# Low rank attention: turned parts transposed by pairs of heads, keys' turned parts beside zeros

## The diff under test

- The queries' turned parts are transposed two heads at a time (128 columns to 128 partitions): head 2p lands on partitions 0 to 63 of slot p, head 2p+1 on 64 to 127. The tile `qr` becomes 128 x 4 x 256.
- The keys' turned parts are transposed by pairs of heads too, both token halves of a block together. `kr` becomes 128 x 8 x 256; GpSimd fills it with zeros in an earlier layer, and DVE copies even heads to partitions 0 to 63 and odd heads to 64 to 127, so that the other half of each head's slot stays zero. A score product of the turned parts now spans 128 partitions.
- ScalarE instead of DVE places the plain keys (but for one of the four), and one small Exp is put ahead of the score units.
- TensorE's order: chunk 135 whole, then the first half of chunk 136, both ahead of the first key transposes; some transposes use other banks, and the output of chunk 136 goes to banks 2 and 3. DVE cuts chunk 136 ahead of scaling the keys.

Left out below: renamed events in calls of `add_and_gain_half`, which now wait for `("kr", 1)` in place of `("kr", 1, 1)`.

```diff
@@ -130,7 +130,7 @@
...
             if name == "kvb":
-                at[name, b] = ((0, 1), (2, 3), (2, 3), (0, 1))[b]
+                at[name, b] = ((0, 1), (2, 3), (2, 3), (2, 3))[b]
             turn += 1
@@ -362,9 +362,10 @@
...
         self.squares = [self.gB[:, G_FF0 % 2, col4(h)] for h in range(2)]
-        self.qr, self.kr = sb(A, [64, 8, T]), sb(A, [64, 8, T])
+        self.qr = sb(A, [128, 4, T])
         self.qraw = sb(A, [128, 2, 1536])
         self.knr = sb(A, [128, 2, D])
+        self.kr = sb(A, [128, 8, T])
         self.ro = self.tmpa[:, 1, :].rearrange("p (h d) -> p h d", h=2)
@@ -485,7 +486,7 @@
...
         else:
-            pairs = [(m.qn[:, n, hs], m.kn[:, n, 0:u.keys]), (m.qr[:, n, hs], m.kr[:, n, 0:u.keys])]
+            pairs = [(m.qn[:, n, hs], m.kn[:, n, 0:u.keys]), (m.qr[:, n // 2, hs], m.kr[:, n, 0:u.keys])]
         w = u.keys * u.sets
@@ -1121,10 +1122,15 @@
...
-    def turn_rope(tag, h, c, k=None):
-        w.wait_ge(*(after("turned", "q", h) if tag == "qr" else after("roped", "k", h, c)))
-        r3 = heads(m.ro[:, h, :], 64)
-        turn((tag, h, c), [r3[:, 4 * c + j, :] for j in range(4)], k)
+    def turn_rope_queries(h, k):
+
+        w.wait_ge(*after("turned", "q", h))
+        turn4(("qr", h), m.ro[:, h, :], 4, k)
+
+    def turn_rope_keys(c, k):
+        for h in range(2):
+            w.wait_ge(*after("roped", "k", h, c))
+        turn(("kr", c), [m.ro[:, h, (2 * c + j) * 128:(2 * c + j + 1) * 128] for h in range(2) for j in range(2)], k)
@@ -1145,25 +1151,22 @@
...
     gemm(133, low_q, ready_q)
-    turn_rope("qr", 0, 0, 6)
-    turn_rope("qr", 0, 1, 7)
+    turn_rope_queries(0, 6)
     gemm(134, low_k, ready_k)
-    turn_rope("qr", 1, 0, 4)
-    turn_rope("qr", 1, 1, 5)
-    turn_query_2(0, 0, 6)
-    gemm(135, low_q, ready_q, (0,))
-    turn_query_2(1, 0, 7)
+    turn_rope_queries(1, 4)
+    turn_query_2(0, 0, 7)
+    gemm(135, low_q, ready_q)
+    turn_query_2(1, 0, 6)
+    gemm(136, low_k, ready_k, (0,))
     turn_keys_2(0, 0, 4)
-    turn_rope("kr", 0, 0, 5)
-    gemm(135, low_q, ready_q, (1,))
-    turn_keys_2(1, 0, 2)
-    turn_rope("kr", 1, 0, 3)
+    turn_keys_2(1, 0, 5)
+    turn_rope_keys(0, 7)
...
         c = u.block
-        ready = [("off", "qr", u.h, c), ("off", "qn", u.h, c)]
-        for h in range(u.h + 1):
-            ready += [("off", "kn", h, c), ("off", "kr", h, c)]
+        w.wait_ge(*after("kr zeros"))
+        ready = [("off", "qr", u.h), ("off", "qn", u.h, c)]
+        ready += [("off", "kn", h, c) for h in range(u.h + 1)] + [("off", "kr", c)]
         scores(u, S_BANKS["mla"](u.i), *ready)
@@ -1186,8 +1189,8 @@
...
             turn_rows(MLA[i - 2], m.P2)
-        if i in (1, 2):
-            gemm(136, low_k, ready_k, (i - 1,))
+        if i == 1:
+            gemm(136, low_k, ready_k, (1,))
         elif i == 6:
@@ -1195,13 +1198,12 @@
...
         if i == 0:
-            turn_keys_2(0, 1, 4)
-            turn_rope("kr", 0, 1, 5)
-            turn_query_2(0, 1, 2)
+            turn_query_2(0, 1, 4)
+            turn_keys_2(0, 1, 5)
         elif i == 1:
-            turn_keys_2(1, 1, 3)
-            turn_query_2(1, 1, 4)
-            turn_rope("kr", 1, 1, 2)
+            turn_keys_2(1, 1, 4)
+            turn_query_2(1, 1, 0)
+            turn_rope_keys(1, 5)
         elif i in (4, 6, 8):
@@ -1768,23 +1770,27 @@
...
     cut(135)
-    for c in range(2):
-        place(("qr", 0, c), m.qr[:, 4 * c:4 * c + 4, half(0)], rows=64)
+    place(("qr", 0), m.qr[:, :, half(0)])
     for h in range(2):
         raw_heads("qb", 1, h, m.qraw[:, h, 512:1024], m.cols("ss", "qa", h), 4)
-    for c in range(2):
-        place(("qr", 1, c), m.qr[:, 4 * c:4 * c + 4, half(1)], rows=64)
+    place(("qr", 1), m.qr[:, :, half(1)])
     for h in range(2):
         raw_heads("kvb", 2, h, m.vv[:, h, 0:512], m.cols("ss", "kva", h), 0)
-    place(("qn", 0, 0), m.qn[:, 0:4, half(0)], m.cst("gqq"))
     cut(136)
-    place(("qn", 1, 0), m.qn[:, 0:4, half(1)], m.cst("gqq"))
+    for h in range(2):
+        place(("qn", h, 0), m.qn[:, 0:4, half(h)], m.cst("gqq"))
     for h in range(2):
...
     qsum = m.cols("qsum", n=32)
+    for h in range(2):
+        place(("kn", h, 0), m.kn[:, 0:4, half(h)], m.cst("gkk"))
+    raw_heads("kvb", 3, 0, m.vv[:, 0, 512:1024], m.cols("ss", "kva", 0), 0)
+    act(m.sqx[:, 320:321], m.half[:, 0:1], ACT.Exp)
     for i in range(9):
...
             place(("qn", i // 2, 1), m.qn[:, 4:8, half(i // 2)], m.cst("gqq"))
+            if i == 0:
+                place(("kn", 0, 1), m.kn[:, 4:8, half(0)], m.cst("gkk"))
         elif i == 5:
@@ -1792,8 +1798,8 @@
...
             exponents(u, m.P2, qsum[:, 16 + u.h * 8 + u.n[0]:16 + u.h * 8 + u.n[-1] + 1])
-        if i in (1, 2):
-            raw_heads("kvb", 3, i - 1, m.vv[:, i - 1, 512:1024], m.cols("ss", "kva", i - 1), 0)
+        if i == 1:
+            raw_heads("kvb", 3, 1, m.vv[:, 1, 512:1024], m.cols("ss", "kva", 1), 0)
         elif i == 6:
@@ -2378,15 +2384,6 @@
...
-    def place(key, dst, scale=None, rows=128):
-
-        w.wait_ge(*after("on", *key))
-        p = bank(*key)[0:rows, :].rearrange("p (k t) -> p k t", t=128)
-        if scale is None:
-            e.tensor_copy(dst, p).then_inc(*out(("off", *key)))
-        else:
-            e.tensor_scalar(dst, p, scale, None, ALU.mult).then_inc(*out(("off", *key)))
-
     def rope_queries(h):
@@ -2410,15 +2407,19 @@
...
         w.wait_ge(*after("turned", "k", h))
-        w.wait_ge(*after("on", "qr", h, 1))
+        w.wait_ge(*after("on", "qr", h))
         tt(heads(m.ro[:, h, c * 256:c * 256 + 256], 64), m.rk[:, h, :].unsqueeze(1).to_broadcast([128, 4, 64]),
...
-    def place_keys_2(h, c):
-        place(("kn", h, c), m.kn[:, 4 * c:4 * c + 4, half(h)], m.cst("gkk"))
-
-    def place_rope(h, c):
-        place(("kr", h, c), m.kr[:, 4 * c:4 * c + 4, half(h)], rows=64)
+    def place_rope(c):
+
+        w.wait_ge(*after("kr zeros"))
+        w.wait_ge(*after("on", "kr", c))
+        p = bank("kr", c).rearrange("p (h k t) -> p k h t", h=2, k=2)
+        for a in range(2):
+            rows = slice(64 * a, 64 * a + 64)
+            t = e.tensor_copy(m.kr[rows, 4 * c + a:4 * c + 4:2, :].rearrange("p k (h t) -> p k h t", h=2), p[rows])
+        t.then_inc(*out(("off", "kr", c)))
@@ -2447,23 +2448,23 @@
...
         head_sums("qb", 1, h, 4)
+    cut(136)
     for h in range(2):
...
         roped_keys(h, 0)
-    place_keys_2(0, 0)
-    place_rope(0, 0)
-    cut(136)
-    place_keys_2(1, 0)
-    place_rope(1, 0)
+    place_rope(0)
     for h in range(2):
         keys(h, 1)
+    for h in range(2):
         roped_keys(h, 1)
...
     for i in range(9):
-        if i in (1, 2):
-            place_keys_2(i - 1, 1)
-            place_rope(i - 1, 1)
+        if i == 2:
+            w.wait_ge(*after("on", "kn", 1, 1))
+            p = bank("kn", 1, 1).rearrange("p (k t) -> p k t", t=128)
+            e.tensor_scalar(m.kn[:, 4:8, half(1)], p, m.cst("gkk"), None, ALU.mult).then_inc(*out(("off", "kn", 1, 1)))
+            place_rope(1)
         elif i == 5:
@@ -2690,6 +2691,7 @@
...
     rms("nwo")
+    e.memset(m.kr[:], 0.0).then_inc(*out(("kr zeros",)))
     rms("dn0")
```

More of the change, by code:

```diff
@@ L2491, in vector_program @@
     for b in range(2):
-        add_and_gain_half("mwo", b, 0, "f2", G_FF1, ("kr", 1, 1))
+        add_and_gain_half("mwo", b, 0, "f2", G_FF1, ("kr", 1))
     cut_by_piece(141)
     split_half("f2", 0, 0)
-    add_and_gain_half("mwo", 0, 1, "f2", G_FF1, ("kr", 1, 1))
+    add_and_gain_half("mwo", 0, 1, "f2", G_FF1, ("kr", 1))
     split_half("f2", 1, 0)
     cut(142)
-    add_and_gain_half("mwo", 1, 1, "f2", G_FF1, ("kr", 1, 1))
+    add_and_gain_half("mwo", 1, 1, "f2", G_FF1, ("kr", 1))
     gated(2, "f2", 141)
```

## The program it belongs to

```python
def mla_mixer(h, k, v, w_q_a, q_a_norm, w_q_b, q_norm, w_out, cos, sin):
    B, T, _ = h.shape
    q = (rms_norm(h @ w_q_a, q_a_norm) @ w_q_b).reshape(B, T, MLA_HEADS, QK_NOPE + QK_ROPE)
    q = rms_norm(q, q_norm)
    q = jnp.concatenate([q[..., :QK_NOPE], apply_rope(q[..., QK_NOPE:], cos, sin)], axis=-1)
    scale = (QK_NOPE + QK_ROPE) ** -0.5
    kpos = jnp.arange(T)

    def block(s0):
        t = s0 + jnp.arange(Q_BLOCK)
        qb = lax.dynamic_slice_in_dim(q, s0, Q_BLOCK, axis=1)
        s = jnp.einsum('bqhd,bkhd->bhqk', qb, k).astype(jnp.float32) * scale
        p = masked_softmax(s, kpos[None, :] <= t[:, None])
        o = jnp.einsum('bhqk,bkhd->bqhd', p.astype(v.dtype), v)
        return o.reshape(B, Q_BLOCK, MLA_HEADS * MLA_V)
...
```

## Baseline

| | us |
|---|---|
| median of 3 runs | 1124.45 (1124.23 to 1124.72) |
| the profiled execution, own time | 1124.31 |
| its span in the profile | 1122.5 |
| TensorE busy, whole span | 1113.4 (99%) |
| DVE busy | 626.3 (56%) |
| ScalarE busy | 584.6 (52%) |
| GpSimd busy | 135.6 (12%) |
| 870 to 880 us: TensorE, DVE, ScalarE busy | 9.29, 8.43, 7.53 |
| 880 to 890 us: TensorE, DVE, ScalarE busy | 10.00, 6.24, 6.09 |

### Profiler output for the unedited kernel

One profiled execution on the slowest core, in us unless ns is written; L12 is line 12 of the kernel. 1 busy time (PEld: TensorE's weight loads), 2 busy tenths in 40 slices (PEclk: granted clock), 3 DMA queues, 4 the chain that ended last, 5 costly groups with the idle time before them and its releaser, 6 DMA issues.

```text
span 1122.5 us, 14248 instructions
## 1 busy us (share of the span) xinstructions
PE 1113.4 (99%) x5907; PEld 933.9 (83%) x5907; DVE 626.3 (56%) x708; ACT 584.6 (52%) x921; POOL 135.6 (12%) x198
## 2 busy tenths in 40 slices
PE   8999999999999999999999999999999999999998
PEld 6877888888999988888778788888888788888887
DVE  5543644567655545556567665555457667555552
ACT  6778654444455534447567264444447656444431
POOL 1022201110232100123220000000014300000000
PEclk9999999999999999999999999999999999999999
DMA  9533443455644555544231255544534245555451
GB/s 342 198 130 130 159 151 118 150 187 187 224 176 177 188 197 183 192 149 154 64 146 52 84 201 181 186 181 164 184 139 168 76 150 187 188 185 184 175 179 65
DMA packets 28528, 183.30 MB, mean 163 GB/s; under 512 B 3488, under 2 KB 3872, under 8 KB 8352
## 3 DMA queue, kind: packets, MB, share of 16 engines
q1 hardware_dynamic: 26928, 177.52, 44.0%
q0 software_dynamic: 1536, 4.87, 1.2%
HBM read 181.34 MB, written 1.05 MB: 162 GB/s over the span
## 4 chain that ended last, share of the span: by engine, by line
PE 94%; DVE 2%; ACT 1%; DMA 1%; issue 0%; SPq 0%; POOL 0%; DVEq 0%; ACTq 0%
PE ps L578 23%; PE ps L581 23%; PE ps L580 23%; PE ps L558 6%; PE ps L721 4%; PE ps L701 3%; PE ps L632 3%; PE ps L633 3%; PE ps L631 3%; DVE t L1824 1%; PE ps L946 1%; DMA t<-in_w 1%; ACT t L1233 1%; PE ps L690 1%; PE ps L788 0%; PE ps L777 0%
## 5 line engine op out<-in xcount | busy, mean ns | idle before, releaser
L1824 DVE TENSOR_TENSOR t<-t 128x2048 fp32r<-128x2048 f32 (+7 forms) x284 | 413.9, 1472 | 339.5 <-ACT t L1233 336.7
L1233 ACT ACTIVATE t<-t 128x2048 fp32r<-128x2048 f32 (+5 forms) x235 | 330.8, 1426 | 276.7 <-PE ps L581 237.7
L578 PE MATMUL ps<-t 128*128 128x512 f32 (+2 forms) x1178 | 465.2, 395 | 1.4 <-DVE t L1824 0.8
L581 PE MATMUL ps<-t 128*128 128x512 f32 (+2 forms) x1178 | 457.4, 388 | 0.0
L580 PE MATMUL ps<-t 128*128 128x512 f32 (+2 forms) x1178 | 456.9, 388 | 0.0
L581 PEld LDWEIGHTS ps<-t 128*128 128x128 f32 x1178 | 221.1, 188 | 45.8
L578 PEld LDWEIGHTS ps<-t 128*128 128x128 f32 x1178 | 221.3, 188 | 44.7 <-DVE t L1824 1.1
L580 PEld LDWEIGHTS ps<-t 128*128 128x128 f32 x1178 | 221.5, 188 | 42.5 <-DVE t L1824 0.4
L2521 POOL TENSOR_TENSOR t<-t 128x32 f32<-128x32 f32 (+8 forms) x108 | 91.8, 861 | 544.0 <-ACT t L1230 471.1
L1230 ACT ACTIVATE t<-ps,t 128x256 f32<-128x256 f32 (+4 forms) x216 | 96.0, 452 | 95.8 <-DVE t L1986 46.4
L558 PE MATMUL ps<-t 128*128 128x128 f32 (+3 forms) x667 | 95.6, 273 | 2.1 <-DVE t L1824 1.1
(11 more groups left out here) (108 smaller groups left out, 554.5 us busy)
## 6 DMA issues: line engine op xcount, KB each, us to landing
t<-in_w SPq DMA_DIRECT2D x157, 1024.0 KB, 4.8
t<-in_w SPq DMA_DIRECT2D x8, 512.0 KB, 3.5
t<-in_w SPq DMA_DIRECT2D x5, 768.0 KB, 4.1
t<-in_g POOLq DMA_DIRECT2D x4, 512.0 KB, 7.0
t<-in_w SPq DMA_DIRECT2D x2, 640.0 KB, 3.8
t<-in_x SPq DMA_DIRECT2D x4, 256.0 KB, 6.3
t<-in_w SPq DMA_DIRECT2D x4, 256.0 KB, 5.4
t<-in_mem POOLq DMA_DIRECT2D x1, 1024.0 KB, 8.5
```

What stands on the lines that cost most here:

```text
L578: e.matmul(o, sh, wh, start=k0 + j == 0, stop=False)
L581: t = e.matmul(o, sl, wh, start=False, stop=last and j == n - 1)
L1233: return e.activation(o, src, ACT.Copy, scale=scale)
L1824: return e.tensor_tensor(o, a, b, op)
```

## Timing with the edit

Run time went down by 0.57%.

The changed kernel takes 1118.09 us (median of 4 runs, 1117.43 to 1118.80) against 1124.59 us (4 runs, 1124.23 to 1124.83): ratio 0.9943, 95% interval 0.9927 to 0.9958. It is faster by about 6.5 us.

What follows compares the result with a forecast made beforehand. TensorE was taken to bound the kernel where the change acts. Savings of 5.0 and 1.7 us, together 6.7, against about 1.3 us of new wait and 0.7 us of covered old waits, gave net about 6 us: 1118.4 us (1116.8 to 1120.6).

Steps and rivals of the forecast that it cites:

- TensorE sets the time in this stage: Between 862 and 925 us the chain of waits is nearly all TensorE work; recorded idle only 0.43 and 0.28 us.
- the alternation costs 5.0 us: In the low rank attention's score units, alternating 128 and 64 partitions costs some 0.08 us a record; removal saves 5.0 us.
- 16 dropped transposes save 1.7 us: Transposing turned parts by pairs of heads drops 16 transposes of 0.109 us each, saving 1.7 us.
- about 1.3 us of new wait: Between last transposes and first scores, two copies of a block, 0.67 us each, add about 1.3 us of wait.
- 0.7 us of old ones: TensorE's old waits for DVE's scaled keys, 0.43 and 0.28 us, are covered by the reordering, saving 0.7 us.
- a few tenths come back: Shorter scores leave ScalarE and DVE less time for exponents and weight chunks in each step; a few tenths may return.
- The strongest way to the other side: Longer ScalarE queue holds every score unit up by over a microsecond, ending at about 1126 us; chance of slower 0.03.

## Looking back

### Why the prediction was right

The main cause: TensorE lost time each time it went from a product over 128 partitions to one over 64, or back, and the score units did so 32 times: about 0.19 us at each of the 26 changes inside the units, and 0.14 to 0.20 us at the last change behind each of the six. With zeros beside the turned parts every product spans 128 partitions and the changes are gone: a unit of four heads fell from 3.14 to 1.78 us, one of two heads with 256 keys from 2.31 to 1.73. Zeros alone, put into the old kernel with its transposes, placements and order as they were, brought it from 1124.75 to 1118.63 us, and the stage (from the first transposes of the queries' turned parts to the last ones of the attention's output) from 49.78 to 43.99. The old kernel with its 64-partition products kept but sorted behind the others in each unit, 12 changes in place of 32, took 1120.56 us, and its stage 45.91. So it is the change that costs, not the 64-partition product.

The rest of the change is worth little: 1.03 us of the stage. In whole times it stands barely clear of the spread: the kernel with the zeros alone took 1118.63 us and the whole change 1118.09, with four executions of each spread over 1.3 to 1.4 us, and everything but the 128-partition products took 1123.03 and 1123.13 us in its two executions at a mean clock of 1.0, where eight of the old kernel at 1.0 took 1124.08 to 1124.87.

The Trainium skill, TensorEngine Tiling (Array Packing), section Tiling Modes, says that changing the tiling mode drains TensorE, and gives no time for it. The traces agree in this: the weight load after each change started 0.33 us late, and the products lost 0.19 us net. That going from 128 to 64 partitions is such a change of mode is not shown by any run.

- That TensorE sets the time in this stage: right. It waited 0.71 us there before and 1.36 us after, in 49.78 and 42.83 us. The reading behind it, that the chain of waits from 862 to 925 us is nearly all TensorE work, was too strong: up to 874.31 us the chain before runs through DVE and GpSimd, and TensorE is 81% of it. That TensorE was busy in that first part too stands in its timeline and not in the chain.

```profile
872.63 1.64 DVE t L1824 x3
...
874.31 0.63 PE ps L558 x4
```

- That the alternation costs 5.0 us, read as some 0.08 us a record (one TensorE instruction in the profile): the mechanism was right and the size short. Weighing units against runs of equal products sees only the changes inside a unit. About a sixth of the cost lay behind the units: what followed each of the six took longer for the last change (0.58 to 0.59 us for four transposes, 0.44 after; 0.43 us for the first product of a weight chunk, 0.23 after). Six of these are 0.9 us, and the zeros alone shortened the stage by 5.79 us.
- That 16 dropped transposes save 1.7 us, and that about 1.3 us of new wait, for DVE's two copies of the turned keys, stands against 0.7 us of old ones: right as a sum. The wait is 1.36 us. With everything but the 128-partition products (a kernel that leaves the odd heads' turned parts out of the scores), the stage was 1.03 us shorter; 16 x 0.109 + 0.71 - 1.36 gives 1.1. No run shows the terms one by one, and that the copies end the wait is likely but not shown: they ended at 879.75 us, a placement by ScalarE at 879.84, and the first scores began at 879.90. Twelve of the 16 dropped transposes lie ahead of this wait; if ScalarE set its end, dropping them only made it longer.
- That a few tenths come back where shorter scores press ScalarE and DVE: not seen. The 1.36 us is the only wait that the profile shows on TensorE from 862 to 925 us.
- Net 6 us forecast, 1118.4 us; 6.5 us measured, 1118.09 us. The stage gave 6.95 us, about 0.9 us more than the sum; that the median comes nearer to the forecast than this is luck, since two of the changed kernel's four executions had a mean clock of 0.998 and took 1118.62 and 1118.80 us, and the two at 1.0 took 1117.43 and 1117.57.
- The strongest way to the other side, a longer ScalarE queue that holds every unit up to about 1126 us: not seen. At most the first unit was held up by it.

### What to carry to other kernels

Where products over 64 partitions stand among products over 128, count the changes and not the products: sort equal ones together, or lay zeros beside the short operand, which here cost one or two fills of 1.80 us on GpSimd (12% busy before) and no time on TensorE: 16 records over 128 partitions took 1.78 us, and with half of them over 64, sorted, 1.98 with one change of 0.19 in it. To price such a change, look at what follows the group too: the last change is paid there. And read a shorter stage by the same two places in both traces, as a change of clock elsewhere can hide a microsecond of it.

### What the runs showed of the hardware that was not expected

A smaller loss of the same kind shows in an earlier stage that the change doesn't touch. The timeline of TensorE of the changed kernel, 598 to 604 us (L722 value products, L702 scores, L559 transposes, L691 masks):

```profile
598.87 0.60 PE L559 MATMUL ps<-t 128*128 128x128 f32 x4
599.40 1.10 PE L722 MATMUL ps<-t 60*128 60x64 f32 x8
600.44 0.28 PE L691 MATMUL ps<-t 128*128 128x240 bf16 x1
600.48 1.06 PE L702 MATMUL ps<-t 128*128 128x60 f32 x8
601.37 0.63 PE L559 MATMUL ps<-t 128*60 128x128 f32 x4
601.83 1.00 PE L722 MATMUL ps<-t 128*128 128x64 f32 x8
602.67 0.60 PE L559 MATMUL ps<-t 128*128 128x128 f32 x4
```

Eight value products over 60 partitions take 1.04 us to the next start, eight of equal width over 128 partitions 0.84, and the four transposes ahead of the former take 0.53 us to the next start, 0.09 more than four elsewhere (0.44). So going in and out costs 0.29 us together, less than twice 0.19. From the second of the eight on, the products start 0.11 us apart, so the loss lies at the two ends of the group. The eight score products at 600.48 go over 128 and 72 partitions in turn (the groups by shape list 32 records of 60 columns for each) and take 0.89 us, 0.111 each: no loss. So in this kernel 60 and 64 partitions pay beside 128, and 72 doesn't. Nor does 66: in the kernel before, the transposes behind four score products over 66 partitions at 149.78 us take 0.44 us, as behind 128.

```profile
150.64 0.44 PE ps L558 x4
```

What filling up the 60-partition operands would give, no run shows.

The clock dipped without a part of the change near it. In the changed kernel's profiled execution the granted clock was 0.66 of full speed between 620 and 625 us, that is, part of it at the lower level of 1.2 GHz, after a wait of 0.76 us:

```profile
620.45 0.58 PE L579 MATMUL ps<-t 128*128 128x512 f32 x1 [0.76 <-DVE t L1830]
620.82 0.63 PE L581 MATMUL ps<-t 128*128 128x512 f32 x1
621.25 0.63 PE L582 MATMUL ps<-t 128*128 128x512 f32 x1
...
624.20 0.39 PE L579 MATMUL ps<-t 128*128 128x512 f32 x1
624.43 0.40 PE L581 MATMUL ps<-t 128*128 128x512 f32 x1
```

Products start 0.43 us apart there and 0.23 us apart again from 624.2 on, and this is where the 1.26 us arose by which the changed kernel came later to the stage: it was 0.28 us ahead of the kernel before at the wait and 1.26 us behind it at the next value products. The kernel before had the same wait (0.78 us) in its profiled execution at a clock of 1.00:

```profile
620.73 0.50 PE L578 MATMUL ps<-t 128*128 128x512 f32 x1 [0.78 <-DVE t L1824]
621.07 0.39 PE L580 MATMUL ps<-t 128*128 128x512 f32 x1
```

So the wait alone doesn't decide it; in later runs five of its 13 executions had a mean clock of 0.998 too. Why eight of ten executions with everything but the 128-partition products had a lower mean clock stays open.
